# Weight loads on GpSimd's queue without their waits for the transposing DMAs, in a 4-layer hybrid encoder step on 8 cores

### What does this kernel compute?

```python
for l in range(DEPTH):                       # 4 layers, D = 2048
    mk, mv = memory_kv(mem_prompt, mem_norm_g[l], w_mem_kv[l])      # 256 memory tokens
    hp = mixer_layer(hp, ...)                # prompt, 2 x 4096 frames
    hs = mixer_layer(hs, ...)                # sample, 8 x 16 frames
y = rms_norm(h, final_norm_g)

def mixer_layer(x, ...):
    z = rms_norm(x, norm_g) @ w_in           # 2048 -> 4864 columns
    # A: GLU -> causal conv (31) -> LayerNorm -> silu -> w_pw, gated
    # B: window attention, 16 query heads x 64, 2 KV heads, T5 bias and sinks, gated
    # C: 4 heads x 128 into the memory tokens, gated
    return x + concat([y_a, y_b, y_c]) @ w_out
```

### What does the change do?

The plan no longer holds a weight load back for transposes, the record of the turns is gone, and so are the waits that GpSimd's queue made for them. `APART` is -99, so the other branch, which places a transpose after a weight load, never moved anything. The plan is computed anew from this, so the orders of all engines may differ from those before.

```diff
@@ Chart.run
-        turned, weight, last_turn = 0.0, -9.0, {"T": None, "MT": None}
...
                     s = max(free[e], ready[key])
-                    if key[1][0] == "w":
-                        s = max(s, turned)
-                    elif key[1][0] in last_turn:
-                        s = max(s, weight + APART)
...
             ended[key] = end
-            if key[1][0] in last_turn:
-                turned, last_turn[key[1][0]] = max(turned, end), key[1]
-            elif key[1][0] == "w":
-                weight = s
-                self.turns[key[1]] = [ev for ev in last_turn.values() if ev]
@@ GpSimd's queue, kind == "w"
                     elif n >= NSLOT:
                         full(e, bank_name(last_quarter(final[units[n - NSLOT]])))
-                    for t in c.turns[ev]:
-                        if t[0] == "T":
-                            a = item_no(*t[1:])
-                            e.wait_ge(pt_land[a % 2], 16 * (a // 2 + 1))
-                        else:
-                            a = mem_no(*t[1:])
-                            e.wait_ge(pmt_land[a % 2], 16 * (a // 2 + 1))
                     src = w_in_d[l, m] if u == "in" else w_mkv_d[l, m] if u == "mkv" else w_out_d[l, m]
                     g.dma_start(out=ring[n % NSLOT], in_=src).then_inc(w_land[n % NSLOT], 16)
```

More of the change, by code:

```diff
@@ L320 @@
 BANKS_HELD = {"main": 5, "score": 4, "conv": 2, "side": 2}
-APART = -99.0
 REACH = {PE: 0.23, ACT: 0.14, DVE: 0.16, POOL: 0.16}
@@ L332, in __init__ @@
         self.steps = {}
-        self.turns = {}
     def add(self, eng, ev, took, rank, after=(), bank=None, frees=None, th=None, th_free=None, moves=None):
```

### What did one profiled run look like?

How to read it: one execution, slowest core, us unless ns; L and a number is a source line. 1 busy time by engine, 2 the same in 40 slices (tenths; PEclk the granted TensorE clock), 3 DMA queues, 4 the chain that set the end, 5 groups by cost and what they waited for, 6 DMA issues and landing times.

```text
span 2311.5 us, 46822 instructions; the slowest of 8 cores (2281.7 to 2311.5 us)
## 1 busy us (share of the span) xinstructions
PE 2183.2 (94%) x15052; PEld 1265.3 (55%) x15052; DVE 1337.0 (58%) x3994; ACT 978.4 (42%) x2877; POOL 366.8 (16%) x466
## 2 busy tenths in 40 slices
PE   5899999999999998999999999899999999789997
PEld 5655554445545655545555565455555665455664
DVE  4625887943362368876336237786645336775646
ACT  3425555523331454554234146454334245354443
POOL 0200241000002104310000211341000211420000
PEclk9999999999999999999999999999999999899998
DMA  9777687638876757885687677697587696696665
GB/s 241 148 114 122 122 140 127 113 74 180 204 167 113 126 100 132 146 141 103 138 203 178 124 125 115 120 147 129 119 218 188 124 154 111 126 121 118 139 145 179
DMA packets 345647, 325.47 MB, mean 141 GB/s; under 512 B 233728, under 2 KB 293568, under 8 KB 342848
## 3 DMA queue, kind: packets, MB, share of 16 engines
q0 software_dynamic: 41440, 141.66, 37.9%
q1 hardware_dynamic: 303968, 180.82, 34.2%
HBM read 356.18 MB, written 61.81 MB: 181 GB/s over the span
## 4 chain that ended last, share of the span: by engine, by line
PE 71%; DVE 11%; DMA 7%; issue 7%; ACT 4%; SPq 0%; DVEq 0%; POOL 0%; ACTq 0%; POOLq 0%
PE ps L1465 41%; PE ps L1655 10%; PE ps L1658 10%; DMA hx<-hx 2%; DVE hx L2043 1%; ACT hx L1751 1%; PE ps L1484 1%; PE ps L1480 1%; DMA za<-cd 1%; PE ps L1629 1%; DMA gy<-xb 1%; DVE hx L1881 1%; DMA za<-ud 1%; PE ps L1604 1%; DVE hx L2159 1%
## 5 line engine op out<-in xcount | busy, mean ns | idle before, releaser
L1465 PE MATMUL ps<-hx,ring 128*128 128x512 bf16 (+11 forms) x6528 | 1171.5, 335 | 22.6 <-DMA ring<-w_in_r 9.0
L1465 PEld LDWEIGHTS ps<-hx,ring 128*128 128x128 bf16 x6528 | 616.0, 99 | 474.4 <-issue 37.6
L1751 ACT ACTIVATE hx<-ps,negm 128x192 bf16<-128x192 f32 x608 | 249.0, 431 | 113.8 <-DVE negm L2019 99.3
L1655 PE MATMUL ps<-gy,ring 128*128 128x448 bf16 (+4 forms) x1344 | 267.7, 334 | 0.0
L1658 PE MATMUL ps<-gy,ring 128*128 128x512 bf16 (+6 forms) x1344 | 260.8, 337 | 0.0
L2019 DVE CUSTOM_DVE_ANT_0 ps<-ps,biasP_s,der 128x192 f32<-128x192 f32 x608 | 216.6, 419 | 64.1 <-PE ps L1533 53.7
L1823 ACT ACTIVATE hx<-za,par 128x448 bf16<-128x448 f32 (+4 forms) x144 | 94.2, 654 | 268.7 <-DVE za L2142 268.7
L2151 DVE TENSOR_TENSOR za<-za 128x448 f32<-128x448 f32 (+6 forms) x180 | 105.3, 585 | 171.3 <-ACT za L1834 169.6
L1465 PE MATMUL ps<-hx 128*128 128x464 bf16 (+9 forms) x1056 | 198.4, 338 | 1.5 <-ACT zb L1780 1.2
L1728 ACT ACTIVATE th<-ps 128x512 f32<-128x512 f32 (+6 forms) x192 | 98.3, 513 | 231.4 <-PE ps L1465 195.9
L1655 PEld LDWEIGHTS ps<-gy,ring 128*128 128x128 bf16 x1344 | 129.1, 97 | 103.2 <-issue 0.4
(11 more groups left out here) (171 smaller groups left out, 2438.7 us busy)
## 6 DMA issues: line engine op xcount, KB each, us to landing
ring<-w_in_r POOLq DMA_DIRECT2D x130, 512.0 KB, 8.2
ring<-w_out_r POOLq DMA_DIRECT2D x56, 512.0 KB, 6.9
ring<-w_mkv_r POOLq DMA_DIRECT2D x27, 512.0 KB, 7.8
xscr<-za SPq DMA_DIRECT2D x48, 256.0 KB, 3.0
hx<-w_in_r POOLq DMA_DIRECT2D x22, 512.0 KB, 9.3
xscr<-za SPq DMA_DIRECT2D x48, 232.0 KB, 7.1
za<-xb SPq DMA_DIRECT2D x8, 1024.0 KB, 13.1
za<-xscr SPq DMA_DIRECT2D x32, 256.0 KB, 4.4
```

What stands on the lines that cost most here:

```text
L1465: mm_ = pe.matmul(ps[:, 0:n], lhsT=wt[:, 128 * k:128 * k + 128], rhs=hT[:, k, t0:t0 + n], start=k == 0, stop=k == KC - 1)
L1655: mm_ = pe.matmul(ps[:, 0:nm], lhsT=w, rhs=y, start=False, stop=q == 3 and k == 3)
L1751: y = ac.activation(out=P[b][:, o:o + 192], in_=ps[:, 192 * x:192 * x + 192], func=AF.Exp, bias=negm[b][:, q:q + 1], scale=-1.0, accum_out ...
```

### How long did it take before?

| | |
|---|---|
| median of 3 runs | 2318.02 us |
| the profiled execution, its own time | 2313.02 us |
| its span on the slowest core (core 3) | 2311.5 us |
| spans of the 8 cores | 2281.7 to 2311.5 us |
| TensorE matmul busy | 2183.2 us, 94% |
| VectorE / ScalarE / GpSimd busy | 1337.0 / 978.4 / 366.8 us |
| mean granted TensorE clock on core 3 | 0.983 |
| GpSimd's DMA queue (q0) | 141.66 MB, 37.9% of 16 DMA engines' span |
| SyncE's DMA queue (q1) | 180.82 MB, 34.2% |

### What did the forecast say?

The prediction took TensorE, busy for 94% of the span, to bound the kernel. Its terms, -2 for earlier loads, -3 for casts and +10 for contention, summed to +5 us, so 2323 us, with a range of 2297 to 2352 us.

### What happened to the run time?

New time over old: 1.0097, so slower.

The changed kernel takes 2341.24 us (median of 13 runs), the kernel before 2318.02 us beside it. The ratio is 1.0097, 95% interval 1.0076 to 1.0117: the change makes the kernel slower by about 1%, some 22 us. Medians take in executions in which one die ran at a lower clock; the ratio leaves them out. In the two profiled executions, 2331.19 and 2313.02 us, the spans of the eight cores have a mean of 2315.0 us after and 2298.0 us before (sum over the cores, divided by 8), so 17.0 us of it can be read in the traces.

A forecast was written before the change was run, and what follows sets the result against it.

The forecast's parts named there:

- the main term: On TensorE, through the transposes: contention from the loads, estimated at 8 to 12 us and entered as +10 in the sum.
- slower as the likeliest side: Whole kernel: chance 0.40 for slower by over 0.3%, 0.33 for within 0.3%, 0.27 for faster by over 0.3%.
- TensorE bounds the kernel: Whole kernel: TensorE is busy for 94% of the span; the change can act only on about 128 us of idle time.
- Loading earlier: TensorE's two waits for weights: earlier loads bring at most 9.0 us, none to 3 counted, -2 in the sum.
- GpSimd's freed queue: GpSimd's conv casts behind the held loads: TensorE waited 18.4 us for them, 10 times; 3 us counted back.
- the prediction's sign here: TensorE's wait for GpSimd's casts: counted as a gain, -3 us in the sum.
- Contention: Some 30 loads beside transposes: 150 to 240 us of delay, mostly hidden; a twentieth, 8 to 12 us, reaches TensorE.
- The new plan: Orders of all engines, computed anew: shifts of a few microseconds either way, with no term in the sum.
- The way to the other side: Transposes keep pace; most of 18.4 + 9.0 us on casts and weights goes: about 2298 us; faster by over 0.3%: 0.27.
- the cost and the relief: TensorE's idle time: cost +10 us from contention, relief -2 from earlier loads and -3 from the casts.

### Why was the prediction right on the direction and the range, and too small on the main term?

The prediction was 2323 us in a range of 2297 to 2352 us, with slower as the likeliest side. Measured were 2341.24 us and a ratio of 1.0097, inside the range and on that side, but some 22 us of loss where 5 were forecast.

The main cause: without their waits, many more 512 KB weight loads start while a transposing DMA of the window attention is in flight (50.4 of 248 per core, for 9.4 before, counted in the traces), and some of the transposes then land far later; the late ones stop ScalarE's exponentials and the value products, and so TensorE. With the waits put back on the same new plan the kernel is level with before (1.0011, interval 0.9984 to 1.0038); with them taken off the old plan it is slower by 0.83% (0.52 to 1.15%); with only those for the window attention's transposes put back it is level again (1.0002), and with only those for the memory attention's it is 0.81% slower. With loads of 64 KB for 512 KB in the changed kernel no transpose of the window attention landed later than 16.9 us.

- *TensorE bounds the kernel, and only its idle time can move.* Right. Its busy time was 2182.9 us after and 2183.2 before; its waits, averaged over the cores, grew from 106.7 to 123.5 us, and the mean span by 17.0 us.
- *Loading earlier brings at most 9 us; 0 to 3 were counted.* The bound held. The waits for weights fell from 7.4 to 0.1 us, but the earlier loads are not what did it: with the loads' waits put back on the new plan they were 0.1 us as well, so the new order did it. With the waits alone taken off the old plan, loading earlier brought 2.4 us (7.4 to 5.0), within what had been counted.
- *GpSimd's freed queue gives 3 us back on the casts.* TensorE's wait for the casts fell from 18.0 to 9.4 us, but what the freed queue is worth depends on the plan: nothing on the old one (18.0 with the waits, 18.1 without), 24.5 us on the new one (33.9 with, 9.4 without). The 8.6 us are what is left after the new order had first made this wait longer. That the prediction's sign here came out right was in part luck.
- *Contention costs 8 to 12 us: some 30 transposes set back by 5 to 8 us each, of which a twentieth reaches TensorE.* This is the step that was too small. TensorE's waits for transposes and exponential grew from 3.4 to 28.0 us, so by 24.6. It was more loads than the some 30 counted (41 more per core started beside a transpose of the window attention), but above all the delay is not spread evenly: the median landing grew only from 4.9 us on the slowest core before to 6.4 us on that of after, and about half of that came with the new plan (5.1 to 6.1 us by core with the loads' waits kept), while the longest went from at most 23.0 to as much as 37.7 us. Two row buffers hide a few microseconds of each transpose; they can't hide 20 or 30 us of a single one. One such event held TensorE for 22.23 us. The prediction let each load set back one transpose by at most about its own landing time; in the event the four loads and the two transposes all became late together, and in half of a stretch of 38 us the engines moved 21 to 92 GB/s while they were counted as busy for 90% or more.
- *The new plan adds a few microseconds either way.* Right for the time within what can be measured (1.0011 with the waits kept), though single waits of TensorE moved by up to 16 us and largely cancelled.
- *The way to the other side, transposes that keep their pace beside the loads, at 2298 us.* The gains on casts and weights came to 15.9 us (8.6 + 7.3), for the reasons just said; that the transposes keep their pace was wrong.

With the measured sizes the sum is 24.6 - 8.6 - 7.3 = 8.7 us, for +5 forecast: the cost and the relief were both two and a half to three times as large as counted and partly cancel. The rest of the 16.8 us is spread over several smaller waits. Part of it is the new plan's own: the gate products of the projection (two waits of 1.0 us together before) are 5.5 us after, and 5.8 us with the loads' waits put back. Other parts come only without the waits: those for the memory keys and values are 3.6 us, for 0.0 both before and with the waits put back, and the conv group's LayerNorm is 15.2 us, for 12.7 before and 13.1 with them. Whether these follow from the late transposes or from other transfers slowed by the loads was not tested by itself; with the waits alone taken off the old plan, TensorE's mean wait for plain transfers of the conv group grew from 1.0 to 7.6 us. With the waits put back on the new plan all waits add up to 107.9 us.

On the sharing: the Trainium skill, DMA: Bandwidth & Descriptors, section "Issuing engines are not separate DMA queues", says that DMAs from different engines run on the same 16 DMA engines and interleave. The trace agrees: loads and transposes became late together, though they were issued by GpSimd and by SyncE. The Trainium skill, Advanced Engine Details and Errata, section "X-Bar Transpose (TRN2)", expects 350 to 400 GB/s of transposes. No run here shows a long stretch of transposes alone to set beside that; the mixed stretch is far below it, with slices as low as 21 GB/s while the engines were counted as busy, and for this mixture the measurement decides.

What stays open is the mechanism inside the DMA engines, and which order does the harm. The waits only keep a load from starting behind the unfinished transposes that the plan has placed ahead of it; a transpose may still start behind an unfinished load, and does in the kernel before, where none landed later than 23.0 us. In the changed kernel 32 of 640 window transposes (8 cores) landed after more than 20 us, and by the traces each of them had a weight load in flight when it started (29, of which 21 saw another load start within 5 us) or one that started within 5 us (3); of the 113 with neither, none took over 7.8 us. With the waits taken off the old plan all 18 such landings had a load in flight at the start, and only 5 also saw one start within 5 us. So a load in flight ahead is nearly always part of it, and no run held transposes back for loads. Nor does every meeting end in a slow stretch: in the kernel before, on core 3, four loads issued from 1939.12 us and a transpose issued at 1939.86 us kept the engines moving 184 to 234 GB/s from about 1942 to 1953 us, and the transpose landed after 15.8 us.

### What carries over to other kernels?

A wait on a queue that no computation needs may be there to keep two kinds of transfer apart: before taking it out, look at who else is in flight when it ends, not only at who waits behind it. Judge a DMA on a tight double buffer by its longest landing, not by its median, since buffers hide the median and one late transfer stops everything. Such a wait can be kept for the transfers that matter alone: here those for the window attention's transposes gave all that the full set gave. They saved nothing beyond it either, as the casts behind them on the queue still cost TensorE 32.4 us, for 33.9 with the full set. And set a kernel with the same order beside the changed one before a gain is put down to a freed queue: the wait for weights fell by 7.3 us here, and the new order alone had done that.

### What did the runs show of the hardware?

- Transposing DMAs and 512 KB loads in flight together can slow each other several times over: in one event four loads landed after 27.1 to 30.2 us and two transposes after 33.1 and 36.8 us, with 21 to 92 GB/s moved in half of the stretch while the engines were counted as busy, where loads land in 8.0 us and transposes in 6.4 us in the median. With loads of 64 KB the transposes' median is 3.8 us.
- A disturbed transpose also holds the issuing queue: 26.63 us for one instruction on SyncE's queue, where the least in the run is 1.28 us (1275 ns) and the median 2.20 us, and nothing else was issued on that queue meanwhile.
- A stall costs more than its length: after 22.23 us of idle time the granted clock was at 0.50, matmuls of 448 columns took 0.40 us instead of 0.23 for the first 4 us, and the clock was back at 1.00 by 1932 us, 8 us after the work had begun again.
